# Input, memory tokens and spatial weights arranged by the host, norms applied behind the products, weights packed by pieces

## The edit

The host hands over the input turned (`x_t`), the memory turned (`mem_t`), the spatial weights turned, the five short gain vectors as columns of one array, the 16 gate columns by themselves, and the weights so that each piece is 128 rows of 1024 contiguous numbers. The turned memory and input are split without their norm. The rows of both are still loaded, for the sums of squares alone; the norm's factor is applied to the keys by a row of factors (`keys_scaled`), to the values where `xo` is evicted, and to the mixer's products where ScalarE evicts them. The key chunks come both before the query chunks, and the first 20 pieces rotate over seven raw buffers, of which four lie where the turned input's high part goes later.

```diff
-    CHUNKS = [("xk", 0), ("xq", 0), ("xk", 1), ("xq", 1), ("xv", 0), ("xv", 1), ("xo", 0), ("xo", 1),
+    CHUNKS = [("xk", 0), ("xk", 1), ("xq", 0), ("xq", 1), ("xv", 0), ("xv", 1), ("xo", 0), ("xo", 1),
...
-    NRAW = 3
+    NRAW, NRAW_DEEP, DEEP = 3, 7, 20
+
+    def raw_no(p):
+        return p % NRAW_DEEP if p < DEEP else (p - DEEP) % NRAW
...
-    X_TR = [STEPS[n] for n in (12, 14, 16, 18, 24, 25, 27, 29)]
-    X_SQUARE = dict(zip((7, 9, 13, 15, 18, 21, 25, 26), range(TT)))
-    X_SCALE = dict(zip((8, 10, 13, 15, 19, 22, 25, 26), range(TT)))
-    X_BEFORE = dict(zip((4, 5, 15, 16, 18, 19, 23, 24), range(TT)))
+    XT_AT = dict(zip((12, 15, 25, 26, 27, 28, 30, 32), (0, 1, 6, 7, 2, 3, 4, 5)))
+    XT_BEFORE = dict(zip((10, 12, 14, 16, 18, 20, 22, 24), XT_AT.values()))
+    X_SQUARE = {24: (0,), 26: (1,), 48: (2,), 49: (3, 4), 50: (5, 6), 51: (7,)}
...
+            def xt_in(k):
+                sp.dma_start(xT_raw[:, k, :], x_t[k]).then_inc(xt_landed[k], 16)
+            for h in range(2):
+                sp.dma_start(memT_raw[:, 4 * h:4 * h + 4, :], mem_t[:, 4 * h:4 * h + 4, :]).then_inc(mem_landed[h], 16)
+                piece(h)
...
+            act.dma_start(columns[:, :], gains).then_inc(columns_landed, 16)
...
+                if kind == "xk":
                     act.wait_ge(mm_done, n + 1)
+                    nc.scalar.activation(k_raw[:, 4 * b + t, :], bank(n, NM), ACT.Copy).then_inc(free_act, 1)
...
+            for h in range(2):
+                act.wait_ge(mem_landed[h], 16)
+                nc.scalar.activation(memT_hi[:, 4 * h:4 * h + 4, :], memT_raw[:, 4 * h:4 * h + 4, :],
+                                     ACT.Copy).then_inc(mem_hi, 1)
+                split(h)
+            for t in range(MT):
+                act.dma_start(tok[:, t, :], memd[t]).then_inc(tok_landed[t], 16)
...
+            def keys_scaled(b):
+                dve.wait_ge(mem_rows_ready, 1)
+                for f in range(4 * b, 4 * b + 4):
+                    dve.wait_ge(free_act, free_count(SNO["xk", b, f % 4], "act"))
+                    ins = nc.vector.tensor_tensor(k_raw[:, f, :], k_raw[:, f, :], mem_rows, ALU.mult)
...
+            def keys_out(b):
+                dve.wait_ge(k_hi, b + 1)
+                fs = slice(4 * b, 4 * b + 4)
+                nc.vector.tensor_tensor(kv_lo[:, fs, :], k_raw[:, fs, :], kv_hi[:, fs, :].bitcast(F32),
+                                        ALU.subtract).then_inc(k_lo, 1)
...
+            def xt_split(k):
+                dve.wait_ge(xt_hi, XT_NO[k] + 1)
+                nc.vector.tensor_tensor(act_lo[:, k, :], xT_raw[:, k, :], act_hi[:, k, :].bitcast(F32),
+                                        ALU.subtract).then_inc(xt_lo, 1)
...
-            nc.tensor.transpose(ps[:, O, 0:NVEC], vec_rows, ident[0:NVEC, 0:NVEC]).then_inc(rows_turned, 1)
...
+                if n == 4:
+                    pe.wait_ge(mem_cols_ready, MT)
+                    for i in range(MT):
+                        ins = nc.tensor.transpose(ps[:, TR, i * P:(i + 1) * P], mem_cols[:, i, :], ident[:, :])
+                    ins.then_inc(mem_rows_turned, 1)
...
+                        if n == 0 and k % 4 == 0:
+                            pe.wait_ge(mem_lo, k // 4 + 1)
...
-                        pe.wait_ge(free_dve, free_count(SNO["xk", b, 3], "dve"))
+                        pe.wait_ge(k_lo, b + 1)
```

More of the change, by code:

```diff
@@ L80, in build, with raw_uses, raw_before @@
     CNO = {c: n for n, c in enumerate(CHUNKS)}
-    SRC = {"xk": (w_xkv, 0), "xv": (w_xkv, D), "xo": (w_xo, 0), "qk": (w_in, 0),
-           "v": (w_in, OFF_V), "g": (w_in, OFF_G), "sv": (w_in, OFF_SV), "u": (w_in, OFF_U),
-           "wo": (w_out, 0), "s": (s_dram, 0), "o": (o_dram, 0)}
+    SRC = {"xk": (w_xkv, 0), "xv": (w_xkv, 8), "xo": (w_xo, 0), "qk": (w_in, 0), "v": (w_in, 4), "g": (w_in, 8),
+           "sv": (w_in, 12), "u": (w_in, 16), "wo": (w_out, 0), "s": (s_dram, 0), "o": (o_dram, 0)}
     NPIECE = 4 * len(CHUNKS)
-    NRAW = 3
+    NRAW, NRAW_DEEP, DEEP = 3, 7, 20
+    def raw_no(p):
+        return p % NRAW_DEEP if p < DEEP else (p - DEEP) % NRAW
+    def raw_uses(p):
+        return sum(raw_no(q) == raw_no(p) for q in range(p))
+    def raw_before(p):
+        return max((q for q in range(p) if raw_no(q) == raw_no(p)), default=None)
     def splits(p):
@@ L182, in build @@
             continue
-        at = {("xk", 1): [("xq", 0, j) for j in (1, 2, 4, 5)],
+        at = {("xq", 1): [("xq", 0, j) for j in (0, 2, 4, 6)],
               ("xv", 0): [("xq", 1, j) for j in (1, 2, 4, 5)]}.get((name, b))
@@ L213, in stage_uses @@
         return sum(stage_no(q) == no for q in range(m))
-    XHS = [("mem", 0), ("mem", 1)] + [(n, t) for n in ("x", "xn2", "xn3") for t in range(TT)]
+    XHS = [(n, t) for n in ("xn2", "xn3") for t in range(TT)]
     XHNO = {g: n for n, g in enumerate(XHS)}
@@ L247, in build, with raw_buf @@
         w_lo = place("w_lo", [P, 2, KT, CW], F32R, at["w_lo"])
-        raw = place("raw", [P, NRAW, 2 * CW], F32, at["raw"])
+        raw = place("raw", [P, NRAW, 2, CW], F32, at["raw"])
+        raw_act = place("raw_act", [P, KT, T], F32, at["act_hi"])
+        memT_raw = place("memT_raw", [P, KT, NM], F32, at["act_hi"])
+        xT_raw = place("xT_raw", [P, KT, T], F32, at["act_lo"])
+        def raw_buf(p):
+            no = raw_no(p)
+            return raw[:, no, :, :] if no < NRAW else raw_act[:, no - NRAW + 2, :].rearrange("p (k n) -> p k n", k=2)
         resid = place("resid", [P, TT, D], F32, at["resid"])
@@ L264, in build @@
         stage = place("stage", [P, 3, CW], F32, at["gain"])
-        stage_a = [place(f"stage_a{i}", [P, CW], F32, at["act_lo"] + (4 * i + 2) * K) for i in range(3)]
+        stage_a = [place(f"stage_a{i}", [P, CW], F32, at["act_hi"] + (24 + 2 * i) * K) for i in range(3)]
         a_rows = place("a_rows", [P, 2, P], F32, at["spare"])
@@ L276, in build @@
         decay = little("decay", [P, TT, 4])
-        VECTORS = [("mem", norm_mem, KT), ("mix", norm_mix_pre, KT), ("x", norm_x_pre, KT),
-                   ("gla", gla_onorm, HEADS), ("bsp", b_spatial, HEADS)]
-        NVEC = sum(v[2] for v in VECTORS)
+        VECTORS = [("mem", KT), ("mix", KT), ("x", KT), ("gla", HEADS), ("bsp", HEADS)]
+        NVEC = sum(w for _, w in VECTORS)
         columns = little("columns", [P, NVEC])
-        vec_rows = wsT[0:NVEC, 0, :]
+        mem_cols, mem_rows = wsT[:, 0:2, :], wsT[:, 2:4, :].rearrange("p a b -> p (a b)")
         pre, o = {}, 0
-        for name, _, w in VECTORS:
+        for name, w in VECTORS:
             pre[name] = columns[:, o:o + w]
@@ L391, in sem @@
             return ctx.enter_context(nc.semaphore(name))
-        raw_landed = [sem(f"raw_landed{i}") for i in range(NRAW)]
+        raw_landed = [sem(f"raw_landed{i}") for i in range(NRAW_DEEP)]
         gu_landed = [[sem(f"gu_landed{i}{h}") for h in range(2)] for i in range(2)]
         small_landed, part_landed = sem("small_landed"), sem("part_landed")
-        rows_landed, rows_landed_pool, gains_landed = (sem("rows_landed"), sem("rows_landed_pool"),
-                                                       sem("gains_landed"))
+        gains_landed = sem("gains_landed")
         tok_landed = [sem(f"tok_landed{i}") for i in range(2)]
@@ L402, in build @@
         consts = sem("consts")
-        rows_turned, columns_ready = sem("rows_turned"), sem("columns_ready")
+        columns_landed, mem_landed = sem("columns_landed"), [sem(f"mem_landed{i}") for i in range(2)]
+        mem_hi, mem_lo = sem("mem_hi"), sem("mem_lo")
+        mem_cols_ready, mem_rows_turned, mem_rows_ready = (sem("mem_cols_ready"), sem("mem_rows_turned"),
+                                                           sem("mem_rows_ready"))
+        k_scaled, k_hi, k_lo = sem("k_scaled"), sem("k_hi"), sem("k_lo")
+        xt_landed, xt_hi, xt_lo = [sem(f"xt_landed{k}") for k in range(KT)], sem("xt_hi"), sem("xt_lo")
+        ws_landed, ws_ready = sem("ws_landed"), sem("ws_ready")
         hi_split, lo_split = sem("hi_split"), sem("lo_split")
@@ L530, in slot_free @@
                 eng.wait_ge(mm_done, LAST[p // 4 - 2] + 1)
[L532 to L535, removed]
         block = ctx.enter_context(nc.Block())
@@ L541, in _ @@
         def _(sp):
-            memd = mem[0].rearrange("(t p) d -> t p d", p=P)
             xd = x[0].rearrange("(t p) d -> t p d", p=P)
             def piece(p):
-                if p >= NRAW:
-                    q = p - NRAW
-                    sp.wait_ge(lo_split, splits(q))
+                if raw_before(p) is not None:
+                    sp.wait_ge(lo_split, splits(raw_before(p)))
                 (name, b), j = CHUNKS[p // 4], p % 4
                 if name == "xq":
-                    sp.dma_start(raw[:, p % NRAW, :],
-                                 w_xqT[(4 * b + j) * P:(4 * b + j + 1) * P, :]).then_inc(raw_landed[p % NRAW], 16)
+                    sp.dma_start(raw_buf(p), w_xqT[(4 * b + j) * P:(4 * b + j + 1) * P, :].rearrange(
```

(160 more changed lines are left out.)

113 lines of the change are left out of this document (43 added, 70 removed).

## What the kernel has to compute

```python
def rmsnorm(x, g):
    y = x * lax.rsqrt(jnp.mean(x * x, axis=-1, keepdims=True) + EPS)
    return y * g

xn = rmsnorm(x, norm_mix_pre)
h = xn @ w_in                       # columns q, k, v, g, a (16), u, sv
gla_out = gla_mixer(q, k, v, g, a, w_gate_up, b_gate, gla_onorm)     # o normed per head
sg_out = u_gelu * (w_spatial * mask @ layernorm(gelu(sv)) + b_spatial)
x = x + rmsnorm(concat(gla_out, sg_out) @ w_out, norm_mix_post)
# cross-attention: memn = rmsnorm(mem, norm_mem)
k, v = memn @ w_xkv
p = softmax((rmsnorm(x, norm_x_pre) @ w_xq) @ k.T * 256 ** -0.5)     # 4 heads of 256
x = x + rmsnorm((p @ v) @ w_xo, norm_x_post)
x = x + rmsnorm(swiglu(rmsnorm(x, norm_ffn_pre)), norm_ffn_post)
```

## The kernel as it stood

| what | value |
|---|---|
| time, median of 3 | 1327.31 us (1325.59 to 1327.61) |
| profiled execution: its time, its span | 1324.63 us, 1322.8 us |
| TensorE busy | 1279.7 us (97%) |
| TensorE weight loads | 1076.0 us (81%) |
| VectorE, ScalarE, GpSimd busy | 738.4, 543.7, 215.1 us |
| moved by DMA | 189.70 MB, mean 143 GB/s |

### One profiled run, no edit

How to read it: one execution, slowest core, us unless ns; L and a number is a source line. 1 busy time by engine, 2 the same in 40 slices (tenths; PEclk the granted TensorE clock), 3 DMA queues, 4 the chain that set the end, 5 groups by cost and what they waited for, 6 DMA issues and landing times.

```text
span 1322.8 us, 17023 instructions
## 1 busy us (share of the span) xinstructions
PE 1279.7 (97%) x6385; PEld 1076.0 (81%) x6385; DVE 738.4 (56%) x1117; ACT 543.7 (41%) x1030; POOL 215.1 (16%) x339
## 2 busy tenths in 40 slices
PE   6989999999999999999998999999999999999996
PEld 5888988778888888888876888888888888888885
DVE  4665241446442564454597666766666556555645
ACT  5776142332232553344463333333333334545431
POOL 1222000111000220002110000001555445000012
PEclk9999999999999999999998999999999999999998
DMA  6768121111132111112024555555455457897723
GB/s 238 258 238 304 56 64 33 38 43 49 61 131 80 48 34 48 64 49 96 34 79 169 192 195 184 200 188 191 148 175 181 152 190 242 270 344 240 231 86 116
DMA packets 75746, 189.70 MB, mean 143 GB/s; under 512 B 9440, under 2 KB 10000, under 8 KB 75664
## 3 DMA queue, kind: packets, MB, share of 16 engines
q1 hardware_dynamic: 64128, 151.35, 33.9%
q0 software_dynamic: 11488, 37.26, 7.6%
q10 hardware_dynamic: 48, 0.01, 0.0%
HBM read 137.20 MB, written 51.38 MB: 143 GB/s over the span
## 4 chain that ended last, share of the span: by engine, by line
PE 89%; DVE 4%; DMA 2%; ACT 2%; issue 1%; POOL 1%; DVEq 0%; SPq 0%; POOLq 0%; ACTq 0%
PE ps L1612 28%; PE ps L1614 28%; PE ps L1613 28%; PE ps L1637 2%; DMA tok<-in_x 1%; DVE w_lo L521 1%; ACT ps L837 1%; PE ps L1725 1%; ACT w_hi L512 0%; DMA wsT<-in_b_spatial 0%; DVE w_lo L1385 0%; POOL rstd L742 0%; PE ps L1699 0%; DMA raw<-in_w_xkv 0%; DMA score_weights<-stage_a 0%
## 5 line engine op out<-in xcount | busy, mean ns | idle before, releaser
L1612 PE MATMUL ps<-w_hi,act_hi 128*128 128x512 f32 (+1 forms) x704 | 273.4, 388 | 0.0
L1614 PE MATMUL ps<-w_hi,act_lo 128*128 128x512 f32 (+1 forms) x704 | 268.0, 381 | 0.0
L1613 PE MATMUL ps<-w_lo,act_hi 128*128 128x512 f32 (+1 forms) x704 | 267.6, 380 | 0.0
L1614 PEld LDWEIGHTS ps<-w_hi,act_lo 128*128 128x128 f32 x704 | 132.2, 188 | 25.5
L1612 PEld LDWEIGHTS ps<-w_hi,act_hi 128*128 128x128 f32 x704 | 132.3, 188 | 25.1 <-issue 1.5
L1613 PEld LDWEIGHTS ps<-w_lo,act_hi 128*128 128x128 f32 x704 | 132.4, 188 | 23.5
L1613 PE MATMUL ps<-act_lo,w_hi 128*128 128x512 f32 x384 | 149.4, 389 | 0.0
L1385 DVE TENSOR_TENSOR w_lo<-wraw,w_hi 128x512 fp32r<-128x512 f32 x132 | 98.4, 748 | 88.9 <-ACT w_hi L984 88.9
L1612 PE MATMUL ps<-sums_hi,w_hi 128*128 128x512 f32 x352 | 138.4, 393 | 6.4 <-ACT ffn L1036 3.9
L1614 PE MATMUL ps<-sums_hi,w_lo 128*128 128x512 f32 x352 | 137.9, 392 | 0.0
L984 ACT ACTIVATE w_hi<-wraw 128x512 fp32r<-128x512 f32 x132 | 82.6, 629 | 88.2 <-PE ps L1614 76.9
(11 more groups left out here) (241 smaller groups left out, 2176.4 us busy)
## 6 DMA issues: line engine op xcount, KB each, us to landing
wraw<-in_w_ffn_gu SPq DMA_DIRECT2D x44, 512.0 KB, 4.3
hidden_a<-ffn POOLq DMA_DIRECT2D x44, 256.0 KB, 2.8
hidden_s<-ffn POOLq DMA_DIRECT2D x44, 256.0 KB, 2.4
raw<-in_w_in SPq DMA_DIRECT2D x20, 512.0 KB, 3.9
wraw<-hidden_s SPq DMA_DIRECT2D x35, 256.0 KB, 3.4
raw<-in_w_xkv SPq DMA_DIRECT2D x16, 512.0 KB, 5.0
wraw<-down_sums SPq DMA_DIRECT2D x31, 256.0 KB, 4.8
wraw<-in_w_ffn_down SPq DMA_DIRECT2D x27, 256.0 KB, 4.2
```

The costliest lines, as they stand in the source:

```text
L1612: nc.tensor.matmul(out_, lh, rh, start=first, stop=False, skip_group_check=onto)
L1613: nc.tensor.matmul(out_, lh, rl, start=False, stop=False, skip_group_check=onto)
L1614: return nc.tensor.matmul(out_, ll, rh, start=False, stop=last, skip_group_check=onto)
```

## On the chip

Run time went down by 1.8%.

The kernel takes 1303.07 us after the change (1302.38 to 1303.62, four runs), beside 1327.46 us before: a ratio of 0.9824 with a 95% interval of 0.9807 to 0.9840, 24.4 us less. The profiled execution took 1303.62 us by its own time, with a span of 1301.8 us.

The account below looks back on a forecast made before the run. It took the second half as bound by TensorE and unchanged, and TensorE as not full in the first 105 us. A 24 us ceiling, less 7 us for transfers and waits, made 17 us less: 1310 us, 1301 to 1321.

Parts of the forecast that it names:

- the prediction's ceiling: First 105 us: 552 matmuls at 0.118 us take 65 us, value products end near 81 instead of 105, at most 24 us.
- The place: Second half, bound by TensorE, stays unmoved; the change acts on the first 105 us, with 576 short matmuls.
- The start: Kernel start: nothing useful before 16.76 us; after, first product at about 10 us, fourth piece used up by 16 us.
- The 12.7 us that it named for the 80 turns: First 105 us: the 80 transposes of memory and input go, 12.7 us of TensorE.
- The term that failed: First 105 us: 7 us left for moving data and for waits at turns between keys, queries and output products.
- 300 GB/s as the demand: Up to 81 us: some 22 to 24 MB have to move, about 300 GB/s.
- the 5 MB more: Memory and input loaded twice, 5 MB more; 4 MB of rows mostly behind the values; 17 us if all exposed.

## Review

### Why the prediction was right, and which term was off

The prediction was 1310 us (1301 to 1321) against 1303.07 measured: the direction and the place were right, the saving was forecast at 17 us and came to 24.4. In the traces it is 21.0; the other 3.4 us come from the profiled execution of the kernel before, which was faster than its median (1324.6 against 1327.5), and no trace shows them. That the measured time is what the prediction's ceiling alone gives (1327 less 24) is in part luck.

**The place.** It said that the second half would not move and that all would be decided in the first 105 us, where 576 short matmuls fold the memory into the attention's weights. The trace agrees: the output products there start at 83.63 instead of 105.45 us, 21.8 us earlier, the mixer's queries 22.0 us earlier, and the traced spans differ by 21.0 us.

**The start.** It took 16.76 us as the first useful work before; the first product ran at 15.44 us, and 16.76 is that of the second piece. After, it expected the first product at about 10 us and the fourth piece of weights used up by 16 us, paced by the splitting of each piece into a high and a low part. That was right: the products of the first four pieces begin at 9.45, 12.13, 13.58 and 14.90 us, each about 0.1 to 0.2 us behind its split, and the first result was read out from 16.47 us. Since the fourth piece began at 19.53 us before, the first 96 short matmuls end only 4.3 us earlier.

**The ceiling.** It took 0.118 us for each of the other 552 matmuls and came to 81 us and a ceiling of 24 us. They took from 16.4 to 83.6 us, 0.122 us each with two small turns among them. The 12.7 us that it named for the 80 turns are their busy time, which overlaps; 64 of them put back cost 5.9 us. The sum didn't use that figure.

**The term that failed** is the 7 us that it took off that ceiling for transfers and for waits at the turns between stages. None of it was there: the trace has no wait in that stretch. The 2.6 us by which the value products end later than 81 us (83.6) are the start (0.4 us) and the 0.122 us per matmul instead of 0.118 (2.2 us). It read a DMA share of 0.95 at 315 GB/s in the kernel before as a pipe nearly full, and 300 GB/s as the demand. After the change the loads ran at 404 to 414 GB/s from 10 to 40 us, so the 5 MB more had room. The busy share didn't tell what the engines could move: 0.95 stood beside 315 GB/s before, and 1.03 beside 414 GB/s after, with more transfers waiting. The Trainium skill (DMA: Bandwidth & Descriptors, "Where 436 GB/s comes from") puts a core's limit for loads from memory at about 358 GB/s; by it a demand of 300 GB/s would have left little room. The windows at 404 to 414 GB/s, measured with one core at work, decide against it here.

**The main cause.** TensorE has no gap left between 25 and 84 us, where the kernel before waited 8.5 us and turned tiles, and two parts of the change did that. The way of the input's rows (load, square, factor, scale, turn) left the lists of the engines there: with it put back and all else kept the kernel took 1315.1 us, 12.1 us more, of which 5.9 us are the 64 turns alone (1308.9 us with only those) and 6.2 us come from the order: 4.4 us are waits for scaled tiles in the trace, the longest 2.9 us, and most of the rest fits a granted clock of 0.57 for 4 us behind it. And seven raw buffers let the weights run ahead: with three the kernel took 1312.8 us, 9.7 us more, with five waits for weights that were not split yet instead of two, and 313 instead of 414 GB/s from 10 to 20 us. Both undone together give 1320.4 us, 17.4 of the 24.3 us between the kernel after and the kernel before (1327.3 beside this run). That is 4.4 us less than the two costs add up to, a difference that isn't clear of noise.

**What did little.** With the weights left in rows of 2 KB the new kernel took 1303.6 us, and packed weights alone took 1.7 us off the old one. Keys first alone took 1.8 us off the old one: the wait for the keys went and others came in its place. Without the loads of the input's rows the old kernel took 5.2 us less, so the landings were a part of the chain's cost and not all of it.

**What stays open.** The remaining 6.9 us (1327.3 less 1320.4) are left for the earlier start, which is 4.3 us in the trace, the key order, the packing and the evictions of the turned tiles; no run splits them. Whether seven buffers would have helped the old kernel alone wasn't tried: they lie where its turned input is written.

### What to carry to other kernels

Where every engine works off one list, look in the chain of waits for a short instruction that was ready before (by 2.1 us here) and stands behind another stage's wait. Moving that stage off the lists helped here; speeding it up was not tried. Loads that run ahead and lists without foreign waits were both needed, and the gain of one part alone looked small in the old kernel (1.7, 1.8 and 5.2 us): the traces of those runs keep 6.8 to 8.3 of the 8.5 us of waits. Don't take a DMA share near 1 as the limit of the memory (0.95 at 315 GB/s here, with 414 still to come): see what the same loads move when more of them are queued.

### What the runs showed of the hardware

The depth of the queue decided the rate and the length of the rows hardly did: in the window from 10 to 20 us 414 GB/s with seven buffers and rows of 4 KB, 396 with seven and 2 KB, 313 with three and 4 KB. Three buffers do not cap the rate: with stores of score weights beside the loads the same run moved 410 GB/s from 50 to 60 us.

A gap costs more than its length when the clock falls behind it. Around a gap of about 2.4 us (90.2 to 92.6 us) in the kernel before:

```profile
90.00:92.00 2.00, 0.23 (x2) 0.03 (x1) 2.00 (x5) 1.67 (x3) 0.00 (x0) 1.00 0.00 0
92.00:94.00 2.00, 1.36 (x6) 1.36 (x7) 2.00 (x3) 0.00 (x0) 0.00 (x0) 0.53 0.14 15
94.00:96.00 2.00, 2.00 (x13) 2.00 (x12) 0.48 (x2) 0.50 (x2) 0.00 (x0) 0.61 0.80 285
96.00:98.00 2.00, 2.00 (x19) 2.00 (x18) 1.34 (x3) 1.91 (x3) 0.00 (x0) 1.00 0.60 221
```

The granted clock is 0.53 and 0.61 behind it, near the lower of the two levels (1.2 and 2.4 GHz), and 13 matmuls run in 2 us instead of 19; until 95.6 us six matmuls and eight turns take about 1.4 us longer than at 1.00. A gap of 2.5 us before 59.76 us in the same trace was followed by a clock of 1.00, and no run shows why. The Trainium skill (TensorE: Matmul & The Clock Gate, "What's actually happening") says that a gate passes all or half of the clock's pulses by how busy TensorE has been; the fall behind the first gap agrees. After the change no window between 10 and 180 us is below 1.00.

One thing is unexplained: in the kernel after, the matmuls before 16.4 us begin 0.21 us apart and those behind it 0.12, while the granted clock reads 1.00 on both sides. In the kernel before the same distance of 0.21 us stands beside a granted clock of 0.50 (18 to 20 us), so the record may miss the lower level here; that isn't shown.

```profile
15.80 0.41 PE L1686 MATMUL ps<-memT_lo,w_hi 128*128 128x256 f32 x1
16.02 0.41 PE L1687 MATMUL ps<-memT_hi,w_lo 128*128 128x256 f32 x1
...
17.46 0.28 PE L1685 MATMUL ps<-memT_hi,w_hi 128*128 128x256 f32 x1
17.58 0.28 PE L1686 MATMUL ps<-memT_lo,w_hi 128*128 128x256 f32 x1
```
